# Thirty-two more tokens by gathered rows, dense products of 352 columns, and eight U tiles per head

## The chip, the core and the metric

The kernel runs on one core of one Trainium2 chip. The metric is the device time of one execution in microseconds. The kernel before took 4857.84 us, the median of three runs (4854.54 to 4858.23).

## The reference

One transformer block for 512 tokens of 2048 features, all in fp32: a state space mixer and a gated linear recurrence, mixed and added to `x`, then a layer of experts, then a final norm. The change lies in the experts:

```
s = einsum('thpd,hpkd->thpk', (h @ w_q), sub_keys)       # 8 heads, 2 halves, 128 keys
s1, i1 = top_k(s[:, :, 0], 16);  s2, i2 = top_k(s[:, :, 1], 16)
top_s, pos = top_k(s1[..., :, None] + s2[..., None, :], 16)
idx = (128 * i1 + i2) at pos;    gate = softmax(top_s)
act = gelu(einsum('td,tkd->tk', x, u[idx]))              # 128 experts of 16384 per token
out = einsum('tk,tkd->td', gate * act, v[idx])
```

## The kernel before

Most of the work is products of a stationary 128x128 tile with up to 512 tokens. Every operand is split into a high part that TensorE multiplies exactly and a low part, the rest, so that a step of a product is three matmuls (`product`, lines 281 to 283), and a tile of 2048 by 128 takes 48 of them. Weights come through a ring of two slots: SyncE loads a tile of 1 MB (`load_tile`), ScalarE copies its high part (`split_high`, line 258), GpSimd or VectorE subtracts it to get the low part (line 263 on GpSimd, line 2238 on VectorE), TensorE multiplies. A slot of the high parts is free once TensorE is done with the tile two places earlier.

The experts are computed in two ways. For tokens 0 to 127 (`OWN`) the rows of U and V that they chose are gathered by GpSimd (`gather`, line 1743). VectorE multiplies each gathered row with the token's features and sums (a dot, `take_dot`, line 2219) and copies the sum into its column (line 2222). For the other 384 tokens (`REST`) all 16384 experts are computed densely: 128 tiles of U, one matmul group of 384 columns each, gelu on ScalarE (line 1976), and a store to memory. The gates that multiply these are built as a table for tokens 128 to 383 (`MADE`, on TensorE from one-hot rows) and by scattered adds for tokens 384 to 511 (line 1947).

`route_stage` runs 144 tiles. For each of 8 heads come two tiles of the query weights, with all 512 tokens, and two tiles of U. ScalarE copies the queries, TensorE matches them with the keys (`match`, line 2087), and VectorE finds the best 16 of each half, then of all sums, in 27 steps (`top_of` and the lines 2170 to 2185), each waiting for the one before. Six further tiles (`FREE_PAIRS`) run while the softmax is done. Then come 32 tiles with the tables of gates between them (`gate_block`), then 74 tiles. GpSimd makes the low parts up to the six free tiles and only then starts the fetches, one scattered add after each. From there VectorE makes the low parts and takes the dots, one per tile beside the tables and three per two tiles behind them. Nothing plans the order: each engine runs its list as it is written, and semaphores tie the lists together. Four slots (`SLOTS`) hold gathered rows; a fetch waits for the dot that frees its slot (`dotted`).

`output_stage` then multiplies the 384 dense tokens' weights with V, group by group, and adds the gathered rows of V for the own tokens.

GpSimd's list in this stage is, in the code:

```
split_low_all(nc, pool, ring, FIRST + 2 * FREE_PAIRS)
pool.wait_ge(own_ready, 1)
for k in range(HK):
    fetch(k)
...
    add_gates(k)
```

Of the kernel before, what the change touches and what calls it, by code (L numbers as in the profile page):

```python
# [58 lines left out]
MADE = REST - CH  # L59
VGROUP = 4  # L60
# [73 lines left out]
class Weights:  # L134
# [7 lines left out]
    def __init__(self, nc, ctx):  # L142
        self.sent_gelu = ctx.enter_context(nc.sbuf_tensor("sent_gelu", [P, 2, REST], F32, side="right"))[:]
# [8 lines left out]
    def load(self, sp, scratch, g, landed):  # L152

        sp.dma_start(self.gelu, scratch["gelu"][ds(VGROUP * g, VGROUP)].rearrange("a p t -> p a t")
                     ).then_inc(landed, 16)
        sp.dma_start(self.gate, scratch["gates"][:, :, ds(VGROUP * g, VGROUP)].rearrange("b i j t -> i b j t")  # L156
                     ).then_inc(landed, 16)
        sp.dma_start(self.gate_added, scratch["gates_added"][:, ds(VGROUP * g, VGROUP)]).then_inc(landed, 16)  # L158

    def weigh(self, vec):  # L160
        by_block = lambda x: x[:, :, 0:MADE].rearrange("p j (b t) -> p j b t", t=GT)
        vec.tensor_tensor(by_block(self.w), by_block(self.gelu), self.gate.rearrange("p b j t -> p j b t"), ALU.mult)
        return vec.tensor_tensor(self.w[:, :, MADE:REST], self.gelu[:, :, MADE:REST], self.gate_added, ALU.mult)
# [1586 lines left out]
def route_stage(nc, dram, ring, sent, h, x, norm_w, rstd, const, scratch, row_of, weight, weights, following):  # L1750
# [10 lines left out]
    with ExitStack() as ctx:  # L1761
# [4 lines left out]
        FIRST = 4 * HEADS  # L1766
        BEFORE = 2 * HEADS
# [7 lines left out]
        SLOTS = 4  # L1775
        TURN_AHEAD = 3
        LATE_PAIRS = PAIRS - FREE_PAIRS - GATE_PAIRS
# [5 lines left out]
        place = sb("place", [P, 2, OWN + MADE])  # L1783
# [8 lines left out]
        rows = x.rearrange("p (s a) t -> p s (a t)", s=SLOTS)  # L1792
        dot = sb("dot", [P, SLOTS])
        dots = sb("dots", [P, HK])
# [26 lines left out]
        added_place = carve(HK)  # L1821

# [21 lines left out]
        own_ready = sem("own_ready")  # L1844
# [6 lines left out]
        own_gelu = sem("own_gelu")  # L1851
# [4 lines left out]
        def _(sp):  # L1856
# [16 lines left out]

            load_keys(2, 0, 0)
# [4 lines left out]
            load_keys(3, 1, 1)  # L1879
            load_query(4, 1, 0)  # L1880
            ring.handover.clear(sp)
            with sp.Fori(0, HEADS - 2) as i:
                load_query(4 * i + 5, i + 1, 1)
                store(4 * i + 2, 2 * i, 0)
                load_keys(4 * i + 6, 2 * i + 2, 0)
                store(4 * i + 3, 2 * i + 1, 1)
                load_keys(4 * i + 7, 2 * i + 3, 1)
                load_query(4 * i + 8, i + 2, 0)
            load_query(FIRST - 3, HEADS - 1, 1)
            store(FIRST - 6, BEFORE - 4, 0)  # L1890
            load_keys(FIRST - 2, BEFORE - 2, 0)
            store(FIRST - 5, BEFORE - 3, 1)
            load_keys(FIRST - 1, BEFORE - 1, 1)
            load_keys(FIRST, BEFORE, 0)
            load_keys(FIRST + 1, BEFORE + 1, 1)
            store(FIRST - 2, BEFORE - 2, 0)
            load_keys(FIRST + 2, BEFORE + 2, 0)
            store(FIRST - 1, BEFORE - 1, 1)

            def turn(i, loads=2):  # L1900

                for s in range(2):
                    if s < loads:
                        load_keys(2 * i + (FIRST + 3 + s), 2 * i + (BEFORE + 3 + s), 1 - s)
                    store(2 * i + (FIRST + s), 2 * i + (BEFORE + s), s)

            for i in range(FREE_PAIRS):
                turn(i)

            def gate_block(blk, buf):  # L1910
                with sp.Fori(0, BLOCK_TURNS) as j:
                    turn(blk * BLOCK_TURNS + j + FREE_PAIRS)
# [4 lines left out]
            with sp.Fori(0, BLOCKS // 2) as b2:  # L1917
                for buf in range(2):
                    gate_block(2 * b2 + buf, buf)
            with sp.Fori(FREE_PAIRS + GATE_PAIRS, PAIRS - 2) as i:  # L1920
                turn(i)
# [6 lines left out]
            turn(PAIRS - 2, 1)  # L1928
            load_ahead(sp, ring, FIRST + 2 * PAIRS, following)
# [7 lines left out]
        def _(pool):  # L1937
            def fetch(k):

                pool.wait_ge(dotted, k + 1)  # L1940
                gather(pool, rows, dram["u_rows"], row_of, k, k % SLOTS).then_inc(gathered[k % SLOTS], 16)

# [8 lines left out]
            split_low_all(nc, pool, ring, FIRST + 2 * FREE_PAIRS)  # L1951
            pool.wait_ge(own_ready, 1)
            for k in range(HK):
                fetch(k)
                if k == 0:
                    pool.wait_ge(added_ready, 1)
                add_gates(k)

        @block.scalar
        def _(act):  # L1960
# [12 lines left out]
            def activate(n, s, turns):  # L1973
                act.wait_ge(ring.used, ring.base + n + 3)
                act.wait_ge(gelu_stored[s], 16 * turns + 16)
                nc.scalar.activation(gelu[:, s], acc[s][:, 0:REST], ACT.Gelu).then_inc(acc_read, 1)  # L1976

            with act.Fori(0, HEADS) as i:
                for s in range(2):
                    next_high(4 * i + s, 2 * i, s)  # L1980
                    act.wait_ge(ring.used, ring.base + 4 * i + (s + 3))
                    act.wait_ge(score_done, 2 * i + (s + 1))
                    nc.scalar.activation(query[:, s], acc[s][:], ACT.Copy).then_inc(acc_read, 1)
                for s in range(2):
                    next_high(4 * i + (2 + s), 2 * i + 1, s)
                    activate(4 * i + (2 + s), s, i)

            def pair(i):
                for s in range(2):
                    next_high(2 * i + (FIRST + s), i + FIRST // 2, s)  # L1990
                    activate(2 * i + (FIRST + s), s, i + HEADS)

            for i in range(FREE_PAIRS):
# [3 lines left out]
                pair(i)  # L1997
# [4 lines left out]
            def ones_of(i, b):  # L2002
# [4 lines left out]
                for g in range(GROUP):  # L2007
                    t = (i * BANKS + b) * GROUP + (OWN + g)
# [7 lines left out]
            def gate_block(blk, buf):  # L2016
                act.wait_ge(table_stored, 16 * blk + 16)
                with act.Fori(0, BLOCK_TURNS) as j:
                    i = blk * BLOCK_TURNS + j
                    for s in range(2):  # L2020
# [674 lines left out]
```

## Time and profile before

| what | value |
|---|---|
| median of three runs | 4857.84 us |
| the profiled execution | 4859.09 us |
| its span | 4857.3 us |
| mean granted TensorE clock | 0.994 |
| PE, PEld | 4780.7 us (98%), 4133.8 us (85%) |
| VectorE, ScalarE, GpSimd | 3168.6 us (65%), 1579.4 us (33%), 1316.1 us (27%) |
| moved | 928.81 MB, 191 GB/s on average |

The profile is of one execution, 1.8 us longer than its span says, since the span runs from the first to the last instruction. PE's busy time adds up matmuls whose ends are modelled and that overlap one another, so the distance between them is read from counts in a stretch of time. The routing of the heads lies between 2480 and 2790 us, the tables of gates between 2840 and 3160 us, the rest of the U tiles ends at 3784 us, and the products with V fill the time from there to the end.

### The profile page before, as it was taken

To read this page: it belongs to the slowest core of one execution; us is meant where nothing else is said; L and a number is where in the kernel's file an instruction comes from. 1 tells how busy PE (TensorE), PEld (TensorE's weight loads), DVE (VectorE), ACT (ScalarE), POOL (GpSimd) and SP (SyncE) were. 2 spreads that over 40 slices of the span, in tenths; PEclk is the share of its full clock that TensorE was granted. 3 is DMA by queue.
4 is the path that set the end of the run, shared out by engine and by line. 5 is a ranking of instruction groups with operands and counts; after the bars stand their busy time and mean duration, and the time that the engine had idled before them with its cause. 6 is when DMAs were issued, how large, how long until landed. Compare 5 with 4: busy or idle time off the path is not lost. (4 is left out here: it accounts for less than half of the span.)

```text
span 4857.3 us, 64058 instructions
## 1 busy us (share of the span) xinstructions
PE 4780.7 (98%) x23758; PEld 4133.8 (85%) x23758; DVE 3168.6 (65%) x4246; ACT 1579.4 (33%) x1534; POOL 1316.1 (27%) x549
## 2 busy tenths in 40 slices
PE   8999999999999999999999999999999899999998
PEld 6777788888888787888879999999999788888887
DVE  5676666888878501001168866667674698888888
ACT  3223333333333312212232268822222222222221
POOL 2333330000000043444434442266662111111110
PEclk9999999999999999999999999999999999999999
DMA  3233233222222334334233378799996898888885
GB/s 124 91 108 109 93 122 109 91 82 98 86 94 95 119 125 167 110 127 175 95 129 114 113 246 279 279 339 336 340 340 221 319 337 318 306 297 308 310 297 201
DMA packets 269597, 928.81 MB, mean 191 GB/s; under 512 B 38576, under 2 KB 129200, under 8 KB 191952
## 3 DMA queue, kind: packets, MB, share of 16 engines
q1 hardware_dynamic: 214224, 659.32, 38.9%
q0 software_dynamic: 55296, 268.53, 15.6%
q8 instruction: 41, 0.67, 0.1%
q14 instruction: 36, 0.29, 0.0%
HBM read 849.25 MB, written 78.51 MB: 191 GB/s over the span
## 5 line engine op out<-in xcount | busy, mean ns | idle before, releaser
L263 POOL TENSOR_TENSOR ring_low<-ring_raw,ring_high 128x2048 fp32r<-128x2048 f32 x161 | 754.3, 4685 | 2080.5 <-ACT ring_high L258 2080.5
L281 PE MATMUL rt_acc<-h_high,ring_high 128*128 128x384 f32 (+1 forms) x2304 | 790.8, 343 | 5.9 <-POOL ring_low L263 3.2
L282 PE MATMUL rt_acc<-h_low,ring_high 128*128 128x384 f32 (+1 forms) x2304 | 785.1, 341 | 0.0
L283 PE MATMUL rt_acc<-h_high,ring_low 128*128 128x384 f32 (+1 forms) x2304 | 784.9, 341 | 0.0
L258 ACT ACTIVATE ring_high<-ring_raw 128x2048 fp32r<-128x2048 f32 x337 | 644.9, 1914 | 392.1 <-PE mix_s_acc L283 126.8
L281 PEld LDWEIGHTS rt_acc<-h_high,ring_high 128*128 128x128 f32 x2304 | 433.3, 188 | 18.8 <-DVE h_low L301 5.0
L283 PEld LDWEIGHTS rt_acc<-h_high,ring_low 128*128 128x128 f32 x2304 | 433.2, 188 | 10.4
L282 PEld LDWEIGHTS rt_acc<-h_low,ring_high 128*128 128x128 f32 x2304 | 433.4, 188 | 9.4
L281 PE MATMUL hg_acc<-h_high,ring_high 128*128 128x512 f32 x1088 | 433.6, 399 | 2.1 <-DVEq L1253 1.6
L283 PE MATMUL hg_acc<-h_high,ring_low 128*128 128x512 f32 x1088 | 425.6, 391 | 0.0
L282 PE MATMUL hg_acc<-h_low,ring_high 128*128 128x512 f32 x1088 | 423.9, 390 | 0.0
L2238 DVE TENSOR_TENSOR ring_low<-ring_raw,ring_high 128x2048 fp32r<-128x2048 f32 x107 | 245.3, 2293 | 263.4 <-ACT ring_high L258 263.4
L1743 POOL DMA_INDIRECT sb_op_rows<-v_tiles,row_of x128 | 120.7, 943 | 977.1 <-DVE x_tok_back L2429 849.8
L281 PE MATMUL ssd_acc<-h_high,ring_high 128*128 128x512 f32 x896 | 357.0, 398 | 9.1 <-DVE h_low L301 5.7
L282 PE MATMUL ssd_acc<-h_low,ring_high 128*128 128x512 f32 x896 | 350.5, 391 | 0.0
L283 PE MATMUL ssd_acc<-h_high,ring_low 128*128 128x512 f32 x896 | 350.5, 391 | 0.0
L2429 DVE SCALAR_TENSOR_TENSOR x_tok_back<-sb_op_rows,own_weight,x_tok_back 128x2048 f32<-128x2048 f32 x128 | 300.4, 2347 | 0.0
L1743 POOL DMA_INDIRECT x_mid_front<-u_rows,row_of x128 | 199.3, 1557 | 353.0 <-DVE sb_rt_dot L2219 332.5
L2219 DVE CUSTOM_DVE_ANT_0 x_mid_front<-x_mid_front,sb_rt_h_tok 128x2048 f32<-128x2048 f32 x128 | 292.7, 2287 | 0.0
L2453 DVE TENSOR_TENSOR x_tok_back<-x_tok_back,op_out 128x512 f32<-128x512 f32 x384 | 261.5, 683 | 43.4 <-PE op_out L2411 40.7
L1947 POOL DMA_INDIRECT gates_added<-sb_rt_added_gate,sb_rt_added_at x128 | 241.5, 1887 | 52.8 <-issue 37.8
L1976 ACT ACTIVATE sent_gelu<-rt_acc 128x384 f32<-128x384 f32 x128 | 63.0, 493 | 560.4 <-PE rt_acc L283 560.3
(330 smaller groups left out, 9683.8 us busy)
## 6 DMA issues: line engine op xcount, KB each, us to landing
ring_raw<-u_tiles SPq DMA_DIRECT2D x128, 1024.0 KB, 5.1
ring_raw<-v_tiles SPq DMA_DIRECT2D x128, 1024.0 KB, 6.2
ring_raw<-w_hg SPq DMA_DIRECT2D x64, 1024.0 KB, 4.9
ring_raw<-w_ssd SPq DMA_DIRECT2D x48, 1024.0 KB, 6.6
ring_raw<-w_mix_s SPq DMA_DIRECT2D x32, 1024.0 KB, 5.4
ring_raw<-w_mix_h SPq DMA_DIRECT2D x32, 1024.0 KB, 4.9
gelu<-sent_gelu SPq DMA_DIRECT2D x128, 192.0 KB, 4.9
weights_gelu<-gelu SPq DMA_DIRECT2D x32, 768.0 KB, 8.2
```

Source lines behind the costliest of these rows:

```text
L258: nc.scalar.activation(ring.high[:, slot], ring.raw[:, slot], ACT.Copy).then_inc(ring.high_ready, 1)
L263: nc.gpsimd.tensor_tensor(ring.low[:, slot], ring.raw[:, slot], ring.high[:, slot].bitcast(F32), ALU.subtract).then_inc(ring.low_ready, 1)
L281: nc.tensor.matmul(out, high[:, m], x_high[:, k, tokens], start=(k == 0), stop=False, skip_group_check=True)
L282: nc.tensor.matmul(out, high[:, m], x_low[:, k, tokens], start=False, stop=False, skip_group_check=True)
L283: last = nc.tensor.matmul(out, low[:, m], x_high[:, k, tokens], start=False, stop=(k == KT - 1), skip_group_check=True)
L1743: return pool.indirect_dma_start(rows[0:OWN, slot], None, table, bass.IndirectOffsetOnAxis(ap=row_of[0:OWN, k:k + 1], axis=0))
L1947: pool.indirect_dma_start(scratch["gates_added"].rearrange("i j (t a) -> (i j t) a", a=1), bass.IndirectOffsetOnAxis(ap=added_at[:, e:e + ...
L1976: nc.scalar.activation(gelu[:, s], acc[s][:, 0:REST], ACT.Gelu).then_inc(acc_read, 1)
L2219: vec.tensor_tensor_reduce(rows[0:OWN, slot], rows[0:OWN, slot], h_tok[0:OWN], 1.0, 0.0, ALU.mult, ALU.add, dot[0:OWN, slot:slot + 1]).the ...
L2238: vec.tensor_tensor(ring.low[:, slot], ring.raw[:, slot], ring.high[:, slot].bitcast(F32), ALU.subtract).then_inc(ring.low_ready, 1)
L2429: vec.scalar_tensor_tensor(x_tok[0:OWN, 0], rows[0:OWN, slot], weight[0:OWN, ds(k, 1)], x_tok[0:OWN, 0], ALU.mult, ALU.add).then_inc(summe ...
L2453: vec.tensor_tensor(x, x, ps_out[(2 * OUTS * buf + OUTS * half + i) % BANKS][:], ALU.add).then_inc(out_added, 1)
```

## The change

- The last 32 tokens (`EXTRA`) leave the dense products of U, which have 352 columns (`DENSE`) in place of 384. The tables of gates are now for tokens 256 to 511 and the scattered adds for tokens 128 to 255. In the products with V these 32 tokens stay: their gelu is set to 1, and their gates are multiplied by the gelu of their dots before the last table of gates is made.
- Each of the 32 tokens has 128 rows to gather. They lie on all 128 partitions in four shares, so that 32 further fetches hold them (`extra_rows`), and 32 further dots (`DOTS` is 160). A few products on TensorE turn these tokens' features and spread the dots (`turn_extra`, `share_of`, `in_share`, `spread`).
- A head has two query tiles and eight U tiles (`KEYS_PER_HEAD`), so that 80 of the 144 tiles lie in the routing of heads. In it GpSimd fetches rows between the low parts (the table `FETCHES`), and VectorE takes the dots between the steps of the search (`after`, `EARLY_DOTS`): 8 in each of the first two heads, 15 in each of the other six, 106 in all. The other 54 follow beside the tables and some tiles behind them, all before the last table.
- There are three slots for rows in place of four; the fourth holds the features of the 32 tokens. Three scattered adds follow each fetch in place of one.

```diff
+EXTRA = 32
+DENSE = REST - EXTRA
+SHARES = P // EXTRA
...
-        FIRST = 4 * HEADS
-        BEFORE = 2 * HEADS
+        KEYS_PER_HEAD = 8
+        PER_HEAD = 2 + KEYS_PER_HEAD
+        FIRST = PER_HEAD * HEADS
+        BEFORE = KEYS_PER_HEAD * HEADS
...
-        SLOTS = 4
+        SLOTS = 3
...
+        DOTS = HK + EXTRA
+        EARLY_DOTS = [8, 8] + [15] * (HEADS - 2)
+        FETCHES = [[0, 0, 0, 0, 0, 0, 2, 1, 2, 3], [2, 1, 1, 1, 1, 1, 1, 0, 0, 0]]
+        FETCHES += [[2, 1, 2, 1, 2, 2, 2, 2, 1, 0]] * (HEADS - 2)
...
-            split_low_all(nc, pool, ring, FIRST + 2 * FREE_PAIRS)
-            pool.wait_ge(own_ready, 1)
-            for k in range(HK):
+            low(1)
+            low(2)
+            k = 0
+            for head in range(HEADS):
+                for t in range(PER_HEAD):
+                    low(PER_HEAD * head + t + 3)
+                    for _ in range(FETCHES[head][t]):
+                        if k % TOPK == 0:
+                            pool.wait_ge(own_ready, k // TOPK + 1)
+                        fetch(k)
+                        k += 1
...
+            for step, k in enumerate(range(k, DOTS)):
...
                 fetch(k)
...
+                while e < min(HK, 3 * step + 3):
+                    add_gates(e)
+                    e += 1
...
-            def project(n, s, tokens=slice(OWN, T)):
+            def project(n, s, tokens=slice(OWN, T - EXTRA)):
...
             project_pieces()
             turn_h()
             project(1, 1, slice(0, T))
+            turn_extra()
...
+            pe.wait_ge(spread_ready, 1)
+            nc.tensor.matmul(ps_score[0][:, 0, 0:EXTRA], spread[:], in_share[:], start=True, stop=True
+                             ).then_inc(extra_placed, 1)
...
+            def take_dot(k):
+
+                slot, turn = k % SLOTS, k // SLOTS
+                row, tok = (rows[0:OWN, slot], h_tok[0:OWN]) if k < HK else (rows[:, slot], extra_tok)
+                dve.wait_ge(gathered[slot], 16 * turn + 16)
+                dve.wait_ge(dot_kept, k + 1)
+                vec.tensor_tensor_reduce(row, row, tok, 1.0, 0.0,
+                                         ALU.mult, ALU.add, dot[:, slot:slot + 1]).then_inc(dotted, 1)
+                dve.wait_ge(dotted, k + (1 + SLOTS))
+                vec.tensor_copy(dots[:, k:k + 1], dot[:, slot:slot + 1]).then_inc(dot_kept, 1)
...
+            STEPS = 27
+
+            def after(ins, head):
+
+                chain.after(ins)
+                step[0] += 1
+                before = sum(EARLY_DOTS[:head])
+                if head > 0:
+                    dots_until(before + max(0, (EARLY_DOTS[head] - 1) * (step[0] - 4) // (STEPS - 4)))
...
+            WITH_DOTS = FIRST_LAST - 4 - FIRST_GATES
+            dots_first = dots_taken[0]
+
+            def spread_dots(n):
+
+                m = n - FIRST_GATES + 1
+                dots_until(min(DOTS, dots_first + -(-(DOTS - dots_first) * m // WITH_DOTS)))
```

How the lists of two engines read around it, first GpSimd's in the routing of heads. Before, it is a loop of two low parts (line 263), and behind the loop the fetches (line 1743) with the scattered adds (line 1947):

```order
L263 TENSOR_TENSOR ring_low<-ring_raw,ring_high 128x2048
L262 REGISTER_ALU
L263 TENSOR_TENSOR ring_low<-ring_raw,ring_high 128x2048
L269 REGISTER_ALU
L269 COMPARE_AND_BRANCH
L1743 DMA x_mid_front<-u_rows,row_of 128x2048
L1947 DMA gates_added<-sb_rt_added_gate,sb_rt_added_at 2097152x1
```

After, in the third head (the low parts are line 270, the fetches line 1750):

```order
L270 TENSOR_TENSOR ring_low<-ring_raw,ring_high 128x2048 x4
L1750 DMA x_mid_front<-u_rows,row_of 128x2048 x2
L270 TENSOR_TENSOR ring_low<-ring_raw,ring_high 128x2048
L1750 DMA x_mid_front<-u_rows,row_of 128x2048
L270 TENSOR_TENSOR ring_low<-ring_raw,ring_high 128x2048
L1750 DMA x_mid_front<-u_rows,row_of 128x2048 x2
```

One or two fetches have moved between the low parts of neighbouring tiles. VectorE's list, from the second half's scores of a head on, is before:

```order
L2167 COPY gate_table<-rt_score 128x512
L2153 MAX gate_table<-gate_table 128x8 x4
L2156 MAX_INDEX gate_table<-gate_table 128x8 x4
L2160 MATCH_REPLACE gate_table<-gate_table 128x128 x4
L2153 MAX gate_table<-gate_table 128x8 x4
```

and after, where line 2249 is a dot with the reading of its sum and line 2252 the copy of the sum:

```order
L2289 COPY gate_table<-rt_score 128x512
L2275 MAX gate_table<-gate_table 128x8 x4
L2249 ISA x_mid_front,sb_rt_dot<-x_mid_front,sb_rt_h_tok 128x2048
L2249 ISA sb_rt_dot 128x1
L2252 COPY sb_rt_dots<-sb_rt_dot 128x1
L2278 MAX_INDEX gate_table<-gate_table 128x8 x4
L2282 MATCH_REPLACE gate_table<-gate_table 128x128 x4
```

A dot with its copy has moved between most of the steps of the search.

## Rows read from the trace of the kernel before

**Rows 1.** The head of the page: span, then busy time and instructions of each engine.
```profile
span 4857.3 us, 64058 instructions
...
PE 4780.7 (98%) x23758; PEld 4133.8 (85%) x23758; DVE 3168.6 (65%) x4246; ACT 1579.4 (33%) x1534; POOL 1316.1 (27%) x549
```

**Rows 2.** Busy time by stretch (us from the start); columns in the first row.
```profile
core 0: us, PE busy (x) PEld busy (x) DVE busy (x) ACT busy (x) POOL busy (x), PEclk, DMA share, GB/s
2300.00:2400.00 100.00, 100.00 (x443) 82.80 (x442) 11.61 (x18) 21.91 (x18) 41.46 (x10) 1.00 0.28 96
2460.00:2500.00 40.00, 36.68 (x191) 32.33 (x190) 16.55 (x62) 15.54 (x17) 14.17 (x4) 0.91 0.38 124
2500.00:2640.00 140.00, 140.00 (x717) 126.18 (x716) 122.51 (x389) 42.34 (x35) 67.27 (x15) 1.00 0.33 115
2640.00:2780.00 140.00, 140.00 (x732) 127.39 (x732) 118.12 (x371) 41.13 (x35) 66.88 (x14) 1.00 0.33 113
2900.00:3000.00 100.00, 100.00 (x635) 100.00 (x634) 67.22 (x117) 80.55 (x140) 24.57 (x21) 1.00 0.78 270
3200.00:3400.00 200.00, 200.00 (x1156) 200.00 (x1155) 141.10 (x134) 55.55 (x48) 134.08 (x73) 1.00 0.95 339
```

**Rows 3.** Line 2073: the weight loads and products of 128 columns, first and last start.
```profile
L2073 PE MATMUL rt_gate<-sb_rt_ident,h_high x16: 222/274/274, 2466.3 to 2469.6; 128*128 128x128 f32 x16
```

**Rows 4.** Timeline, 2811 to 2820 us: start, us, engine, line, operation, idle before.
```profile
2811.61 0.49 ACT L1976 ACTIVATE sent_gelu<-rt_acc 128x384 f32<-128x384 f32 x1 [6.02 <-PE rt_acc L283]
2812.00 1.91 ACT L258 ACTIVATE ring_high<-ring_raw 128x2048 fp32r<-128x2048 f32 x1
...
2813.98 4.62 POOL L263 TENSOR_TENSOR ring_low<-ring_raw,ring_high 128x2048 fp32r<-128x2048 f32 x1 [3.70 <-ACT ring_high L258]
...
2819.93 0.49 ACT L1976 ACTIVATE sent_gelu<-rt_acc 128x384 f32<-128x384 f32 x1 [6.02 <-PE rt_acc L283]
```

**Rows 5.** Line 263, the low parts on GpSimd: ns min/median/max.
```profile
L263 POOL TENSOR_TENSOR ring_low<-ring_raw,ring_high x161: 4544/4603/6035, 56.8 to 2830.6; 128x2048 fp32r<-128x2048 f32 x161
```

**Rows 6.** Groups of VectorE in seven heads (2500 to 2780 us), costliest first.
```profile
L2183 DVE TENSOR_TENSOR gate_table<-gate_table 128x1024 f32<-128x1024 f32 x14 | 47.2, 3369 | 0.5
...
L2180 DVE TENSOR_TENSOR gate_table<-gate_table,sb_rt_count 128x1024 f32<-128x1024 f32 x14 | 17.2, 1226 | 0.5
...
L2170 DVE CAST gate_table<-gate_table 128x128 f32<-128x128 uint32 x7 | 9.7, 1382 | 0.2
L2172 DVE TENSOR_TENSOR gate_table<-gate_table 128x1024 f32<-128x1024 f32 x7 | 8.6, 1225 | 0.2
```

**Rows 7.** Timeline, 2638 to 2646 us: a low part between two VectorE products.
```profile
2638.89 1.23 DVE L2180 TENSOR_TENSOR gate_table<-gate_table,sb_rt_count 128x1024 f32<-128x1024 f32 x1
2639.17 5.41 POOL L263 TENSOR_TENSOR ring_low<-ring_raw,ring_high 128x2048 fp32r<-128x2048 f32 x1 [5.04 <-ACT ring_high L258]
2640.15 5.51 DVE L2183 TENSOR_TENSOR gate_table<-gate_table 128x1024 f32<-128x1024 f32 x1
```

**Rows 8.** Timeline, 173 us: a copy of 4 elements behind a low part.
```profile
173.32 4.80 POOL L263 TENSOR_TENSOR ring_low<-ring_raw,ring_high 128x2048 fp32r<-128x2048 f32 x1 [3.76 <-ACT ring_high L258]
173.57 4.57 DVE L860 COPY sb_ssd_chunk_dec<-sb_ssd_decay 128x4 f32<-128x4 f32 x1
```

**Rows 9.** Timeline, 3175 to 3181 us: two dots in a row and a fetch.
```profile
3175.25 2.28 DVE L2219 CUSTOM_DVE_ANT_0 x_mid_front<-x_mid_front,sb_rt_h_tok 128x2048 f32<-128x2048 f32 x1
...
3177.58 0.15 DVE L2222 COPY sb_rt_dots<-sb_rt_dot 128x1 f32<-128x1 f32 x1
3177.70 2.29 DVE L2219 CUSTOM_DVE_ANT_0 x_mid_front<-x_mid_front,sb_rt_h_tok 128x2048 f32<-128x2048 f32 x1
3177.82 3.03 POOL L1743 DMA_INDIRECT x_mid_front<-u_rows,row_of  x1 [4.87 <-DVE sb_rt_dot L2219]
```

**Rows 10.** Line 1743, the fetches in both their stages: ns, and us to landing.
```profile
L1743 POOL DMA_INDIRECT x_mid_front<-u_rows,row_of x128: 972/982/3036, 2835.4 to 3677.0; - x128
...
DMA to landing us min/median/max: 5.4/7.5/15.7
```

More of the change, by code:

```diff
@@ L1889, in _, with head_turn @@
[L1889 to L1900, printed above, removed]
+            def head_turn(i, last=False):
+                for t in range(PER_HEAD):
+                    n = PER_HEAD * i + t
+                    ahead = t + 3
+                    if ahead < PER_HEAD:
+                        load_keys(n + 3, KEYS_PER_HEAD * i + ahead - 2, (t + 1) % 2)
+                    elif ahead < PER_HEAD + 2 and not last:
+                        load_query(n + 3, i + 1, ahead - PER_HEAD)
+                    else:
+                        load_keys(n + 3, KEYS_PER_HEAD * (i + 1) + (t + 3 - PER_HEAD if last else 0), (t + 1) % 2)
+                    if t >= 2:
+                        store(n, KEYS_PER_HEAD * i + t - 2, t % 2)
@@ L1902, in turn @@
+            head_turn(0)
+            sp.wait_ge(extra_kept, 1)
+            for q in range(1, SHARES):
+                sp.dma_start(extra_tok[q * EXTRA:(q + 1) * EXTRA], extra_tok[0:EXTRA]).then_inc(extra_shared, 16)
+            with sp.Fori(1, HEADS - 1) as i:
+                head_turn(i)
+            head_turn(HEADS - 1, True)
+            def turn(n, loads=2):
                 for s in range(2):
                     if s < loads:
-                        load_keys(2 * i + (FIRST + 3 + s), 2 * i + (BEFORE + 3 + s), 1 - s)
@@ L2160, in top_of @@
                             ins = vec.match_replace(src(c), dst(c)[:, j:j + 8], src(c), NEG)
-                        chain.after(ins)
+                        after(ins, head)
             for head in range(PEER_HEADS):
+                step = [0]
                 for s in range(2):
@@ new lines, in _ @@
+                    after(vec.tensor_tensor(hit, hit, top_key[:, half].unsqueeze(2).to_broadcast(full),
+                                            ALU.mult), head)
+                    after(vec.tensor_reduce(chosen[:, half, :, head], hit, AX_X, ALU.add), head)
+                assert step[0] == STEPS
+                own = slice(TOPK * head, TOPK * (head + 1))
+                chain.after(vec.scalar_tensor_tensor(extra_at[0:OWN, own], chosen[0:OWN, 1, 0, head], float(KEYS),
+                                                     chosen[0:OWN, 0, 0, head], ALU.mult, ALU.add))
@@ new lines, in _ @@
+            dve.wait_ge(extra_placed, 1)
+            chain.after(vec.tensor_tensor(gate[:, T - EXTRA:T], gate[:, T - EXTRA:T], ps_score[0][:, 0, 0:EXTRA],
+                                          ALU.mult))
+            for j in range(BLOCK_TURNS):
+                gate_pair(j + LAST_BLOCK * BLOCK_TURNS, 2 * j + FIRST_LAST)
+            vec.tensor_tensor(weight[0:OWN], weight[0:OWN], dots[0:OWN, 0:HK], ALU.mult)
+            for n in range(FIRST_END, KT + KEYS):
+                if n == KT + KEYS - 2:
@@ L2264, in _ @@
-                for k in range(done, following_dots):
-                    take_dot(k, k % SLOTS, k // SLOTS)
             low(KT + KEYS + 1, 1)
-            dve.wait_ge(own_gelu, 1)
-            vec.tensor_tensor(weight[0:OWN], weight[0:OWN], dots[0:OWN], ALU.mult)
     ring.base += KT + KEYS
```

330 lines of the change are left out of this document (195 added, 135 removed).

## The prediction

> **What bounds the kernel now.** The head of the page comes first: TensorE is busy for 4780.7 of 4857.3 us [rows 1], so time is won by taking work from it, and lost where another engine makes it wait. Since busy times of matmuls overlap, their distance is read from the stretches. Where all have 512 columns, 443 fit in 100 us, one per 0.2257 us; where all have 384, 1156 fit in 200 us, one per 0.1730 us [rows 2]. The granted clock is 1.00 in both, which is the level of 2.4 GHz. In the routing of heads TensorE has no idle time (140.00 of 140) and VectorE is busy for 118 to 123 of 140 us [rows 2].
>
> Next comes what a tile of U waits for. ScalarE starts the gelu of one tile at 2811.61, then its high part ends at 2813.91, GpSimd's low part at 2818.60, and the next gelu starts at 2819.93 [rows 4]. So the low part is ready 7.0 us after TensorE gave the slot free, in a turn of 8.3 us.
>
> Last, how GpSimd and VectorE stand to each other. A low part that began inside a product of VectorE took 5.41 us where 4.60 is usual [rows 5, 7]; the next product, which takes 1.23 us alone, as its like in line 2180 does [rows 6], took 5.51 us and ended 1.1 us behind the low part [rows 7]. A copy of 4 elements that began 0.25 us into a low part took 4.57 us and ended with it [rows 8]. A fetch that began 0.12 us into a dot took 3.03 us in place of 0.98 and ended behind it [rows 9, 10]. Whichever of the two comes first, the other stands still until it is done. Before the change, the dots and the low parts of GpSimd never meet: the fetches start where GpSimd has made its last low part.
>
> **The narrower products.** 128 columns are worth 0.2257 - 0.1730 = 0.0527 us, so 32 are worth 0.0132 us. With 48 matmuls in each of 128 tiles this is 6144 x 0.0132 = **81 us less**. That weight loads allow it is seen from products of 128 columns, each with a load of its own: 16 pairs (line 2073, and 2074 behind it) start between 2466.3 and 2469.6 us, one per 0.11 us [rows 3], well under the 0.1598 us that 352 columns want. PEld is busy for 200 of 200 us beside the 384 columns [rows 2]. The Trainium skill (Perfetto Trace Analysis, Identifying the Most-Contended Engine) takes the busy share of weight loads as the measure of how near TensorE is to its roofline; by it nothing is left here and this term would be 0. The row with 0.11 us decides for 81.
>
> **A head after the change.** TensorE's work is two query tiles of 48 x 0.2257 = 10.8 us, eight U tiles of 48 x 0.1598 = 7.7 us, and 16 short products for the match at 0.11 us: 21.7 + 61.4 + 1.8 = **84.8 us**. The low part, ready after 7.0 us, now has 0.7 us to spare in a turn of 7.7, and the fetches of the tile before stand ahead of it in GpSimd's list.
>
> Against that stands what GpSimd and VectorE must do one after the other:
> - Ten low parts of 4.60 us [rows 5]: 46.0 us.
> - The search of a head: 122.51 + 118.12 us of VectorE for seven heads [rows 2], 34.4 us each. In it line 2183 comes twice with a mean of 3.37 us where its like takes 1.23 [rows 6]; the 4.3 us between are waiting, and 30.1 us of work are left.
> - Fifteen dots, 2.45 us from start to start with the reading and the copy [rows 9]: 36.8 us.
>
> If nothing overlapped, a head would take 46.0 + 30.1 + 36.8 = 112.9 us. If all overlapped that may, only the low parts, the dots and the five products of two inputs (lines 2172, 2180, 2183 [rows 6], 6.1 us) would stand in one row: 88.9 us. Both are above 84.8. Between them lie 24.0 us of steps that run beside a low part without harm, 22 of them, 1.1 us each. The first dot comes behind the sixth step, so one low part is covered whole (4.6 us). The other nine find VectorE either in a dot or in a step. Dots make up 36.8 of the 66.9 us of its work, 55%. A low part that waits for a dot starts when the dot ends, and then the copy behind the dot waits for the low part; nothing overlaps. The copy has one element and the row shows one of four, but it is the nearest, so I take it to wait. The other 45% overlap about one step: 9 x 0.45 x 1.1 = 4.5 us. I take 112.9 - 9.1 = 103.8 us, which is 19.0 more than TensorE wants. For the six heads with 15 dots: **114 us more**, with 25 (6 x 4.1) and 169 (6 x 28.1) as ends.
>
> That a dot and a low part exclude each other is shown by no row, since they never meet; the rows show it for other products with a low part, and for a dot with a fetch. The Trainium skill (SBUF — State Buffer, Who interferes with whom) says that a VectorE instruction with two inputs in SBUF and a GpSimd instruction that reads SBUF exclude each other for their whole length; the dot has two such inputs.
>
> **The rest.** The eight dots of the first head stand behind its search and those of the second among its steps: 46.0 + 30.1 + 8 x 2.45 = 95.7 us in a row, and about 84 with the overlap, so nothing. But the first fetches of the second head wait for dots whose rows were fetched last; one landing, 7.5 us [rows 10], say **8 us more**. The turn of the 32 tokens' features is 32 products at 0.11: **3.5 us**. Behind the heads, the second dot waits for a fetch that stands behind three scattered adds, and VectorE's one-hot rows and low part stand behind that dot; about one landing, **7.5 us**, with 0 as the other end. Before the last table, TensorE waits for the gelu of the dots, the spread and the handovers: three short operations like the gelu of 0.49 us [rows 4], **1.5 us**. The 54 later dots are 1.2 per tile. Beside the tables VectorE was busy for 67 of 100 us with about one per tile and behind them for 141 of 200 with one and a half [rows 2]; there they stay hidden. The gelu of the own tokens, which stood behind the last tile, now lies earlier, beside products.
>
> **The sum**, against the profiled execution's 4859.1 us: 4859.1 - 81 + 114 + 8 + 3.5 + 7.5 + 1.5 = 4912.6. That execution is 1.3 us above the median, so I predict **4911 us**.
>
> **The rivals.**
> - *The dots are hidden.* VectorE's work in a head is 66.9 of 84.8 us, so if dots and low parts run side by side there is room: 4911 - 114 = **4797 us, faster**. For it: the dot's row shows only that it holds off a fetch. If they do exclude each other and pack without loss, 25 us come on top, 4822. The point from which it is decided is a head of 84.8 + 81 / 6 = 98 us; below that the change wins, small terms aside. Chance 27%.
> - *The transfers.* A head has 25 transfers of 1.05 MB and eight stores, 27.8 MB. At the 339 GB/s of the busiest stretch, where the share is 0.95 [rows 2], this is 82 us of 84.8, so on average they fit. A tile with two fetches moves 3.1 MB, 9.3 us in a turn of 7.7; six of them in a head, if none is made up for, cost 9.8 us a head, 59 us in all. With dots hidden this gives **4856 us, no change**. Against it: landings of 7.5 us with tiles and dots at once [rows 10]. Chance 8%.
> - *Weight loads bound.* The first term is 0, a head of TensorE is 89.9 us and loses 13.9: 4859.1 + 83 + 20.5 - 1.3 = **4961 us**. Rows 3 speak against it. Chance 3%.
>
> **How the numbers follow.** My forecast has 62%; its own range is 4850 to 4975. Above its middle lies the end without overlap (169 in place of 114), and the clock: in a stretch where TensorE was busy for 36.68 of 40 us the granted clock was 0.91, partly the level of 1.2 GHz [rows 2], so waits in every tile may cost more than their length. The range of 4800 to 4965 leaves out about one in ten on each side. About 0.2%, 10 us, is what a measurement of this kernel can tell from no change. Faster by more: 27%, all of the first rival; within: 8%; slower: 65%.
>
> **What would show it.** In the changed profile, 384-column rows should give way to 352 columns at 0.160 us apart. In the heads TensorE should idle several us per head, waiting for GpSimd's low part, and GpSimd for the dots; a head should be near 104 us from one match to the next. Dots or their copies should have means well above 2.29 and 0.15 us there, ending with low parts, and low parts means above 4.6. If TensorE is as busy as before, or dots keep 2.29 us among the low parts, the main step is wrong.

## The result, and the profile after

The changed kernel takes **5002.09 us** (median of 4 runs, 5000.44 to 5006.4); the kernel before takes 4858.03 us on the same chip (4 runs, 4854.54 to 4858.46). The ratio is 1.0300, interval 1.0282 to 1.0317. It is slower, as forecast, but by 144 us where 53 were forecast, and outside the range.

The head of the page of the changed kernel (profiled time 5002.61 us), beside [rows 1]:

```profile
span 5000.5 us, 63521 instructions
PE 4770.0 (95%) x23794; PEld 4106.1 (82%) x23794; DVE 3326.7 (67%) x4320; ACT 1575.5 (32%) x1534; POOL 1632.1 (33%) x629
```

TensorE is busy about as long as before, in a span 143 us longer. With the same narrower products alone (e5 below) it is busy for 4703.3 us, so, as an estimate, some 67 us of its busy time here come from the lower clock. Its added idle time is in two stages. The stretches (busy us of each engine with its instructions, then clock, DMA share and GB/s; beside [rows 2]) show two heads, two pieces of the stage of the tables, and what follows up to the last table:

```profile
2778.00:2880.00 102.00, 88.98 (x492) 83.50 (x491) 95.54 (x145) 25.61 (x22) 70.56 (x26) 0.95 0.76 271
2880.00:2983.00 103.00, 90.84 (x498) 85.24 (x497) 96.70 (x158) 25.62 (x22) 73.19 (x26) 0.95 0.73 269
3312.00:3520.00 208.00, 171.25 (x1078) 169.54 (x1079) 118.75 (x212) 131.55 (x225) 160.68 (x81) 0.91 0.74 232
3520.00:3735.00 215.00, 182.24 (x1108) 179.55 (x1107) 123.20 (x184) 115.61 (x183) 177.56 (x94) 0.93 0.80 261
3735.00:3922.00 187.00, 185.83 (x1177) 185.54 (x1177) 94.02 (x98) 77.33 (x96) 17.14 (x11) 1.00 0.64 233
```

**The heads.** TensorE stands idle for 12 to 13 of 103 us, and the clock is at 0.95, between its two levels of 1.2 and 2.4 GHz. VectorE is busy for 94% of a head, where it was 84 to 88% before. The waits from 2490 to 3312 us (total, times, longest) name both sides:

```profile
POOL x_mid_front L1750 <- DVE sb_rt_dot L2249: 124.4, 44, 4.6
PE rt_acc L288 <- POOL ring_low L270: 81.8, 30, 5.5
```

The timeline of VectorE and of GpSimd at 3027 us (start, us, engine, line, operation) shows what no row of before could, a dot that meets a low part:

```profile
3027.86 4.61 POOL L270 TENSOR_TENSOR ring_low<-ring_raw,ring_high 128x2048 fp32r<-128x2048 f32 x1 [0.31 <-ACT ring_high L265]
3034.90 0.96 POOL L1750 DMA_INDIRECT x_mid_front<-u_rows,row_of  x1 [2.43 <-DVE sb_rt_dot L2249]
...
3028.16 6.46 DVE L2249 CUSTOM_DVE_ANT_0 x_mid_front<-x_mid_front,sb_rt_h_tok 128x2048 f32<-128x2048 f32 x1
```

The low part ends at 3032.47. The dot behind it ends at 3034.62, 2.15 us later, about its own length of 2.29: it stood still until then. Of the 106 early dots 32 take over 2.6 us. The low parts are a little longer too: the longest takes 6.725 us, where it was 6.035 [rows 5], and their mean in the heads (2490 to 3100 us) is 4.95, where it was 4.81 (2500 to 2780). The copies of the dots are not. Lines 270, 2249 and 2252 (ns min/median/max):

```profile
L270 POOL TENSOR_TENSOR ring_low<-ring_raw,ring_high x209: 4508/4603/6725, 56.5 to 3314.4; 128x2048 fp32r<-128x2048 f32 x105
L2249 DVE CUSTOM_DVE_ANT_0 x_mid_front<-x_mid_front,sb_rt_h_tok x128: 2277/2293/6576, 2551.4 to 3540.5; 128x2048 f32<-128x2048 f32 x128
L2252 DVE COPY sb_rt_dots<-sb_rt_dot x160: 153/154/157, 2553.8 to 3805.1; 128x1 f32<-128x1 f32 x160
```

**The tables.** From 3312 to 3735 us TensorE is idle for 70 of 423 us, and its clock falls to 0.91 and 0.93. GpSimd is busy for 338. The waits there:

```profile
DVE x_mid_front L2249 <- DMA x_mid_front<-u_rows,row_of: 84.3, 19, 9.2
DVE x_mid_front L2249 <- DMA x_mid_front<-u_rows,sb_rt_extra_rows: 80.3, 14, 12.5
PE rt_gate L2182 <- DVE sb_rt_hot L2353: 52.2, 8, 11.9
POOL gates_added L1984 <- issue: 36.6, 120, 0.3
POOL gates_added L1984 <- DMA gates_added<-sb_rt_added_gate,sb_rt_added_at: 27.5, 7, 7.3
POOL x_mid_front L1750 <- issue: 13.1, 43, 0.3
```

GpSimd has no time to spare here: 338 us busy, 50 us ahead of its fetches and adds, and 27.5 us in which it waits, behind every 16 adds, until these have landed, are some 415 of the 423 us. For a dot it does not wait once.

The timeline of GpSimd from 3384, then of VectorE and of TensorE, shows one turn of that chain. An add waits 7.25 us until earlier ones have landed, so that the fetch two adds on comes only at 3388.02; then three scattered adds, and the next fetch at 3394.94. VectorE waits 9.18 us for the first fetch's rows, its one-hot rows (line 2353) stand behind the dot, and TensorE's gate products behind those:

```profile
3384.30 1.56 POOL L1984 DMA_INDIRECT gates_added<-sb_rt_added_gate,sb_rt_added_at  x1 [7.25 <-DMA gates_added<-sb_rt_added_gate,sb_rt_added_at]
...
3388.02 1.01 POOL L1750 DMA_INDIRECT x_mid_front<-u_rows,row_of  x1 [0.30 <-issue]
3389.33 1.58 POOL L1984 DMA_INDIRECT gates_added<-sb_rt_added_gate,sb_rt_added_at  x1 [0.30 <-issue]
3391.22 1.56 POOL L1984 DMA_INDIRECT gates_added<-sb_rt_added_gate,sb_rt_added_at  x1 [0.30 <-issue]
3393.08 1.55 POOL L1984 DMA_INDIRECT gates_added<-sb_rt_added_gate,sb_rt_added_at  x1 [0.30 <-issue]
3394.94 1.78 POOL L1750 DMA_INDIRECT x_mid_front<-u_rows,row_of  x1 [0.30 <-issue]
3397.03 1.58 POOL L1984 DMA_INDIRECT gates_added<-sb_rt_added_gate,sb_rt_added_at  x1 [0.30 <-issue]
3398.91 2.92 POOL L1984 DMA_INDIRECT gates_added<-sb_rt_added_gate,sb_rt_added_at  x1 [0.30 <-issue]
...
3393.55 2.29 DVE L2249 CUSTOM_DVE_ANT_0 x_mid_front<-x_mid_front,sb_rt_h_tok 128x2048 f32<-128x2048 f32 x1 [9.18 <-DMA x_mid_front<-u_rows,row_of]
...
3398.12 2.27 DVE L2359 TENSOR_TENSOR ring_low<-ring_raw,ring_high 128x2048 fp32r<-128x2048 f32 x1
...
3397.12 3.14 PE L2182 MATMUL rt_gate<-sb_rt_hot 128*128 128x128 f32 x13 [11.89 <-DVE sb_rt_hot L2353]
```

The add at 3398.91 takes 2.92 us instead of 1.56; it ends 1.44 us after VectorE's low part of 3398.12, which it met. All 128 adds have a mean of 2.18 us. With a fetch of 1.22 us (the mean of 44 in this stretch) and 0.30 us ahead of each instruction, GpSimd needs 1.22 + 3 x 2.18 + 4 x 0.3 = 9.0 us for a dot, without its waits for adds to land. At 1.2 dots a tile, of 7.7 us or of 9.5 where gate products lie between (from gelu to gelu in e1), TensorE wants one every 6.3 to 7.7 us. So a tile with one dot keeps its 9.4 us from gelu to gelu, and up to 3520 us the tiles with two dots take 16.9, 24.5, 22.9 and 18.9 us; the two longest come right behind waits of 7.25 and 6.37 us for adds to land. No run separates the adds' own time from these waits.

### The profile page after: what moved, and what is told of

Read it like the earlier page. It is cut to its first block and busy times, and to the rows that moved or that the text cites. A ratio compares the mean times of both kernels' runs of the same rounds, so it can differ in the third digit from the quotient of the medians.

```text
span 5000.5 us, 63521 instructions
## 1 busy us (share of the span) xinstructions
PE 4770.0 (95%) x23794; PEld 4106.1 (82%) x23794; DVE 3326.7 (67%) x4320; ACT 1575.5 (32%) x1534; POOL 1632.1 (33%) x629
## 5 line engine op out<-in xcount | busy, mean ns | idle before, releaser
L270 POOL TENSOR_TENSOR ring_low<-ring_raw,ring_high 128x2048 fp32r<-128x2048 f32 x209 | 997.6, 4774 | 2020.4 <-ACT ring_high L265 2019.4
L288 PE MATMUL rt_acc<-h_high,ring_high 128*128 128x352 f32 (+1 forms) x2304 | 791.4, 343 | 105.6 <-POOL ring_low L270 85.6
L289 PE MATMUL rt_acc<-h_low,ring_high 128*128 128x352 f32 (+1 forms) x2304 | 779.2, 338 | 0.0
L290 PE MATMUL rt_acc<-h_high,ring_low 128*128 128x352 f32 (+1 forms) x2304 | 777.8, 338 | 0.0
L288 PEld LDWEIGHTS rt_acc<-h_high,ring_high 128*128 128x128 f32 x2304 | 448.9, 195 | 132.9 <-issue 101.8
L2249 DVE CUSTOM_DVE_ANT_0 x_mid_front<-x_mid_front,sb_rt_h_tok 128x2048 f32<-128x2048 f32 x128 | 398.5, 3113 | 142.4 <-DMA x_mid_front<-u_rows,row_of 114.1
L1984 POOL DMA_INDIRECT gates_added<-sb_rt_added_gate,sb_rt_added_at x128 | 279.5, 2184 | 70.4 <-issue 36.6
L2034 ACT ACTIVATE sent_gelu<-rt_acc 128x352 f32<-128x352 f32 x128 | 59.5, 465 | 616.4 <-PE rt_acc L290 616.4
L2503 ACT ACTIVATE sb_op_more_high<-ring_raw 128x2048 fp32r<-128x2048 f32 x64 | 119.4, 1909 | 384.4 <-PE op_out L2549 357.5
L290 PEld LDWEIGHTS hg_acc<-h_high,ring_low 128*128 128x128 f32 x1088 | 204.2, 188 | 44.2
```

The costliest lines, as they stand in the source:

```text
L270: nc.gpsimd.tensor_tensor(ring.low[:, slot], ring.raw[:, slot], ring.high[:, slot].bitcast(F32), ALU.subtract).then_inc(ring.low_ready, 1)
L288: nc.tensor.matmul(out, high[:, m], x_high[:, k, tokens], start=(k == 0), stop=False, skip_group_check=True)
L289: nc.tensor.matmul(out, high[:, m], x_low[:, k, tokens], start=False, stop=False, skip_group_check=True)
L290: last = nc.tensor.matmul(out, low[:, m], x_high[:, k, tokens], start=False, stop=(k == KT - 1), skip_group_check=True)
L1984: pool.indirect_dma_start(scratch["gates_added"].rearrange("i j (t a) -> (i j t) a", a=1), bass.IndirectOffsetOnAxis(ap=added_at[:, e:e + ...
L2249: vec.tensor_tensor_reduce(row, row, tok, 1.0, 0.0, ALU.mult, ALU.add, dot[:, slot:slot + 1]).then_inc(dotted, 1)
```

## The experiments

Each experiment has a kernel before of its own beside it (medians of 4853.7 to 4856.7 us). The table divides each profiled span at two copies of scores, read from the timeline: a head (from the first copy of the third head to that of the eighth, by five), and the rest (from the first copy of the eighth to the end).

| kernel | time, us | ratio to before, interval | head, us | rest, us |
|---|---|---|---|---|
| changed kernel | 5002.1 | 1.0300 (1.0282 to 1.0317) | 104.0 | 1810.8 |
| e1, two adds a fetch | 4923.0 | 1.0138 (1.0122 to 1.0155) | 104.2 | 1738.1 |
| e2, no adds | 4903.3 | 1.0103 (1.0086 to 1.0119) | 103.9 | 1716.8 |
| e3, short early dots | 4887.0 | 1.0072 (1.0056 to 1.0089) | 85.9 | 1798.4 |
| e4, own tokens in PSUM | 4931.5 | 1.0158 (1.0141 to 1.0175) | 93.8 | 1801.8 |
| e5, kernel before with 352 columns | 4782.3 | 0.9852 (0.9836 to 0.9868) | | |
| e6, PSUM and two adds | 4850.6 | 0.9994 (0.9984 to 1.0003) | 93.2 | 1719.9 |
| e7, e6 with 13 early dots | 4910.2 | 1.0116 (1.0099 to 1.0133) | 91.4 | 1787.7 |
| e8, e6 with 11 early dots | 4946.4 | 1.0189 (1.0172 to 1.0206) | 87.6 | 1840.6 |
| **e9, e6 with one fetch moved** | **4824.7** | **0.9932 (0.9915 to 0.9948)** | 89.9 | 1711.4 |
| e10, e9 with 14 early dots | 4833.2 | 0.9955 (0.9938 to 0.9971) | 88.8 | 1726.3 |
| e11, e9 with 13, 1.5 adds | 4844.1 | 0.9974 (0.9964 to 0.9985) | 90.2 | 1726.6 |
| e12, e9 without PSUM | 4915.8 | 1.0128 (1.0111 to 1.0144) | 104.5 | 1725.1 |

### e1: two scattered adds behind a fetch

```diff
-                while e < min(HK, 3 * step + 3):
+                while e < min(HK, 2 * step + 2):
                     add_gates(e)
                     e += 1
+            for e in range(e, HK):
+                add_gates(e)
```

> Two scattered adds behind each fetch instead of three; the 20 left over follow after the last fetch. Theory (GpSimd's list sets the stage of the tables: fetch 1.3 us and three adds of about 2.5 us with their turns are 8.8 to 9.6 us for each dot, where VectorE wants one in 7.7 us): a step becomes about 6.3 us, the dots no longer wait for their rows, TensorE in the stage of the tables goes from 171 busy of 208 us to over 200, and the time from 5002 us to 4890 to 4930. Rival (the rows land late because the transfers are full): the same rows are moved, VectorE's waits for u_rows stay at about 85 us and the time within 15 us of 5002. The heads stay at 103 us each under both.

Measured: 4922.97 us, 79 less; the heads are as long as before, and 72.7 us of the gain lie behind the first score copy of the eighth head. The stretches of e1 in the tables, and VectorE's waits for rows there (3309 to 3740 us):

```profile
3309.00:3517.00 208.00, 198.72 (x1310) 197.59 (x1309) 147.82 (x263) 160.98 (x275) 159.41 (x81) 0.98 0.87 296
3517.00:3667.00 150.00, 150.00 (x977) 150.00 (x977) 104.69 (x142) 90.26 (x138) 110.82 (x59) 1.00 0.91 318
...
DVE x_mid_front L2251 <- DMA x_mid_front<-u_rows,row_of: 22.2, 5, 7.6
DVE x_mid_front L2251 <- DMA x_mid_front<-u_rows,sb_rt_extra_rows: 22.0, 8, 5.9
```

The same rows are moved, faster (296 to 318 GB/s where it was 232 and 261), and the waits for them fall from 164.6 to 44.2 us. The transfers were not full: they were asked for too late. GpSimd's list, with what it waits for, is the cause.

### e2: no scattered adds

```diff
-                while e < min(HK, 3 * step + 3):
-                    add_gates(e)
-                    e += 1
...
-            for done in added:
-                sp.wait_ge(done, 16 * TOPK)
```

> Leaves out the 128 scattered adds and SyncE's wait for them, so the gates of the chunk that they serve are not made. Theory (GpSimd's list): no better than the kernel with two adds by more than 15 us, since one fetch and two adds already fit between two dots; 4880 to 4920 us. Rival (the adds hurt through their transfers of single numbers or by VectorE's two-input operations holding GpSimd, not by their place in its list): clearly below the kernel with two adds, by 30 us or more.

Measured: 4903.33 us, 20 less than e1, between what both expected. VectorE waits for no rows in the tables at all. Now it is GpSimd that waits for dots (3307 to 3740 us):

```profile
POOL x_mid_front L1750 <- DVE sb_rt_dot L2244: 273.4, 40, 9.0
```

So two adds a fetch still cost about 20 us, against 99 for three. That the adds' transfers slow the rows is not the cause: from 3330 to 3700 us rows land 6.3 us after their fetch in the changed kernel (median of the 25 whose landing the trace has), and 8.1 us after it in e2 (of 51). What is left is the adds' time in GpSimd's list; whether the last 20 us are all that, the run doesn't tell.

### e3: short early dots

```diff
                 dve.wait_ge(dot_kept, k + 1)
+                if k < sum(EARLY_DOTS):
+                    row, tok = row[:, 0:64], tok[:, 0:64]
                 vec.tensor_tensor_reduce(row, row, tok, 1.0, 0.0,
```

> The 106 early dots read 64 of their 2048 columns, so most of these products is left out; fetches, copies and waits stay. Theory (VectorE's dots, by their length and by what they hold on GpSimd, make a head 103 us): a head falls to TensorE's own 85 us, six times 18 us less, 5002 to about 4890 us. Rival (the fetched rows and the eight tiles of a head fill the transfers, or the fetches on GpSimd delay the low parts): the heads stay at 98 us or more and the time over 4965 us.

Measured: 4887.04 us, and 85.9 us a head, where TensorE's own was put at 84.8. Two heads in a stretch each:

```profile
2657.00:2829.00 172.00, 171.14 (x994) 162.77 (x994) 106.76 (x314) 51.26 (x45) 125.51 (x50) 1.00 0.82 322
2829.00:3001.00 172.00, 171.53 (x996) 162.98 (x995) 105.61 (x314) 51.48 (x46) 125.96 (x50) 1.00 0.82 322
```

All fetches and all eight tiles are still moved, at 322 GB/s, and TensorE hardly waits. So the transfers, and the fetches' own time on GpSimd, cost the heads next to nothing here; the dots do. This run takes away both their time on VectorE and what they hold on GpSimd; e4 parts the two.

### e4: own tokens in PSUM for the early dots

The four banks that the gate products use later become one tensor, the two turns change places, and the own tokens' features stay in it through the heads.

```diff
-        ps_gate = [ps(f"gate{i}", [P, T]) for i in range(BANKS)]
+        gate_banks = ps("gates", [P, BANKS, T])
+        ps_gate = [gate_banks[:, i] for i in range(BANKS)]
...
-            turn_h()
+            turn_extra()
             project(1, 1, slice(0, T))
-            turn_extra()
+            turn_h()
...
+                if k < sum(EARLY_DOTS):
+                    tok = gate_banks[:].rearrange("p a t -> p (a t)")
                 dve.wait_ge(gathered[slot], 16 * turn + 16)
```

> The early dots read the own tokens from PSUM, where the turn leaves them, so that they have one input from SBUF and not two. Theory (a dot with two inputs from SBUF and a low part on GpSimd exclude each other: dots of 6.5 us behind low parts, low parts of 4.77 us instead of 4.55): the early dots all take about 2.3 us, VectorE's list of a head falls from 97 to some 85 us and the heads to 85 to 90 us, 4890 to 4930 us in all. Rival (VectorE's list is too long by itself, or an operation with one input from PSUM is slower or holds GpSimd as well): heads of 98 us or more, 4970 us or more.

Measured: 4931.53 us, 71 less, just above what the theory gave; 93.8 us a head, longer than its 85 to 90 and shorter than the rival's 98. The early dots, and one that lies inside a low part:

```profile
L2252 DVE CUSTOM_DVE_ANT_0 x_mid_front<-x_mid_front,rt_gates x106: 2276/2287/2292, 2548.0 to 3213.9; 128x2048 f32<-128x2048 f32 x106
...
2786.86 5.21 POOL L270 TENSOR_TENSOR ring_low<-ring_raw,ring_high 128x2048 fp32r<-128x2048 f32 x1 [1.94 <-ACT ring_high L265]
...
2789.06 2.29 DVE L2252 CUSTOM_DVE_ANT_0 x_mid_front<-x_mid_front,rt_gates 128x2048 f32<-128x2048 f32 x1
```

No early dot is held any more (longest 2.292 us, where it was 6.576), so the exclusion is shown; what still made 93.8 us was not.

### e5: 352 columns alone

```diff
-            def project(n, s, tokens=slice(OWN, T)):
+            def project(n, s, tokens=slice(OWN, T - 32)):
```

This is made in the kernel before; the U products of the last 32 tokens are left out.

> The kernel before with its U products over 352 columns instead of 384, nothing else; the products of the last 32 tokens are left out. Theory (the first term of the forecast: 6144 matmuls at 0.1598 instead of 0.1730 us): 81 us less than before, 4765 to 4790 us. Rival (what else is busy beside the products sets the pace there, the transfers at 0.9 of their share, the weight loads or VectorE with GpSimd): less than half of it, over 4815 us.

Measured: 4782.32 us, 72 less than before (by the interval 64 to 80), where 81 was the term. A stretch with 352-column products alone:

```profile
3400.00:3600.00 200.00, 200.00 (x1243) 200.00 (x1242) 152.47 (x143) 59.85 (x52) 163.35 (x80) 1.00 1.00 369
```

1243 products in 200 us are one per 0.1609 us, where the term had 0.1598; 6144 x (0.1730 - 0.1609) = 74 us. Weight loads are busy for 200 of 200 us and still the products came closer together. The Trainium skill (Perfetto Trace Analysis, Identifying the Most-Contended Engine) names that share, beside MFU, as what tells how near TensorE is to its roofline; here it was 200 of 200 at 384 columns already [rows 2], and 72 us were to be had. By that share alone there was nothing to win, and the measurement decides.

### e6: both repairs

The edits of e1 and e4 together.

> Own tokens in PSUM for the early dots, and two scattered adds behind a fetch. Theory (two separate losses, one in the heads and one in the stage of the tables): the gains add, 5002 less 79 less 71, 4840 to 4865 us, no longer measurably slower than before. Rival (one list delays the other, so that a gain in the heads is paid back among the tables): over 4880 us.

Measured: 4850.58 us; 5002.09 - 79 - 71 is 4852. The losses are separate and add up. Nothing is lost against the kernel before, nor gained.

### e7 and e8: 13 and 11 early dots

```diff
-        EARLY_DOTS = [8, 8] + [15] * (HEADS - 2)
+        EARLY_DOTS = [8, 8] + [13] * (HEADS - 2)
...
-        FETCHES += [[2, 1, 2, 1, 2, 2, 2, 2, 1, 0]] * (HEADS - 2)
+        FETCHES += [[1, 1, 1, 1, 2, 2, 2, 1, 1, 1]] * (HEADS - 2)
```

(e8: 11, and `[1, 1, 1, 1, 2, 1, 1, 1, 1, 1]`.)

> As the kernel with both, but 13 early dots in each of the six steady heads instead of 15, so 66 dots instead of 54 beside the tables. Theory (what is left in the heads is the length of the lists: each dot less takes 2.4 us from VectorE and about 1.4 us from GpSimd): heads of 94 us fall to 88 to 90 and the time to 4815 to 4835 us. Rival (GpSimd's list among the tables is full with 66 fetches and 128 adds): no less than the kernel with both, 4850 us or more.

> As before it with 11 early dots in a steady head and 78 among the tables. Theory: heads of 85 to 87 us, bounded by TensorE alone, and 4795 to 4820 us. Rival (GpSimd's list among the tables is over full: 78 fetches of 1.3 us and 128 adds of 2.2 to 2.5 us in some 430 us): TensorE waits there again and the time is above that of 13 early dots.

Measured: 4910.20 and 4946.44 us. Both theories fall, and both rivals hold. The heads do get shorter (91.4 and 87.6 us), but the rest grows by 68 and 121 us. A stretch in the tables of e8, and waits there:

```profile
3290.00:3520.00 230.00, 179.87 (x1112) 176.29 (x1113) 148.33 (x247) 142.20 (x243) 197.87 (x93) 0.90 0.82 274
...
DVE x_mid_front L2254 <- DMA x_mid_front<-u_rows,row_of: 93.9, 18, 12.0
PE rt_gates L2185 <- DVE sb_rt_hot L2358: 57.2, 10, 12.2
```

GpSimd is busy for 198 of 230 us, and the picture is that of the changed kernel: a dot moved out of the heads comes back as a fetch in a list that is full.

### e9: one fetch moved

In e6 TensorE still waits 4.05 us at the turn from one head to the next. GpSimd's timeline ahead of that product shows a low part of the next head that stands behind two fetches, each waiting for a dot, the first of them behind a VectorE instruction (line 2305) that itself waited for a low part:

```profile
2900.47 4.61 POOL L270 TENSOR_TENSOR ring_low<-ring_raw,ring_high 128x2048 fp32r<-128x2048 f32 x1
2907.74 0.95 POOL L1750 DMA_INDIRECT x_mid_front<-u_rows,row_of  x1 [2.66 <-DVE sb_rt_dot L2254]
2910.36 1.86 POOL L1750 DMA_INDIRECT x_mid_front<-u_rows,row_of  x1 [1.67 <-DVE sb_rt_dot L2254]
2912.24 4.82 POOL L270 TENSOR_TENSOR ring_low<-ring_raw,ring_high 128x2048 fp32r<-128x2048 f32 x1
...
2901.07 4.08 DVE L2305 TENSOR_SCALAR gate_table<-gate_table 128x64 uint32<-128x64 uint32 x1
...
2917.20 0.79 PE L288 MATMUL rt_acc<-h_high,ring_high 128*128 128x512 f32 x1 [4.05 <-POOL ring_low L270]
```

```diff
-        FETCHES += [[2, 1, 2, 1, 2, 2, 2, 2, 1, 0]] * (HEADS - 2)
+        FETCHES += [[2, 1, 2, 1, 2, 2, 1, 2, 1, 1]] * (HEADS - 2)
```

> The kernel with both (own tokens in PSUM, two adds a fetch), with one of the two fetches behind the low part of a head's seventh tile put behind that of the tenth instead; 15 early dots a head stay. Theory (the 4.0 us that TensorE waits at the turn from one head to the next, and its half clock after that, come from two fetches that wait for dots while the next head's first low part stands behind them in GpSimd's list): the 4.0 us gap goes in each of six heads, with the slow stretch behind it 5 to 7 us a head, 4850 to 4808 to 4825 us. Rival (VectorE's list of a head is the bound at 93 us, the gap only shows it): heads stay at 92 us or more, time within 10 us of 4850.

Measured: **4824.66 us**, 0.9932 of before (0.9915 to 0.9948), the fastest kernel here whose dots and adds are complete. TensorE's waits for low parts from 2600 to 3330 us, and a stretch of the heads:

```profile
PE rt_acc L288 <- POOL ring_low L270: 14.7, 18, 2.5
...
2846.00:3024.00 178.00, 173.70 (x991) 164.02 (x991) 171.92 (x315) 51.04 (x44) 125.75 (x50) 0.99 0.82 310
```

The gap of 4.05 us is gone (the longest wait is 2.5), and the clock is at 0.99. VectorE is now busy for 172 of 178 us; the heads are 4 us from those of e3. That VectorE's list is next is not shown: e11, with two dots fewer in a head, has heads of 90.2 us.

### e10 and e11: fewer early dots and fewer adds

```diff
-        EARLY_DOTS = [8, 8] + [15] * (HEADS - 2)
+        EARLY_DOTS = [8, 8] + [14] * (HEADS - 2)
...
-                while e < min(HK, 2 * step + 2):
+                while e < min(HK, 7 * (step + 1) // 4):
```

(One early fetch a head less; e11: 13, two fetches less, and `3 * (step + 1) // 2`.)

> As that, with 14 early dots a head (60 among the tables) and 1.75 adds a fetch. Theory (GpSimd's list among the tables is what decides: 60 fetches of 1.3 us and 105 adds of 2.5 us are 340 of 430 us): no new waits there, heads 1 to 2 us shorter than with 15 dots, 4800 to 4820 us. Rival (the landing of the rows limits the dots among the tables, not the adds): 20 us or more above the kernel with 15.

> 13 early dots a head (66 among the tables) and 1.5 adds a fetch; the run with 13 and two adds took 4910 us. Theory (GpSimd's list): 66 fetches of 1.3 and 99 adds of 2.5 us are 333 us instead of 406, so the tables lose little and the time is 4805 to 4830 us. Rival (landing of the rows): 4880 us or more.

Measured: 4833.24 and 4844.05 us, 13 and 14 us above what the theories gave. e11 is 36 us below its rival's 4880. e10 is 9 us above e9, where its rival had 20 or more and the theory a gain, so it decides for neither. Beside e7 (13 early dots, two adds, 4910.20) e11 has the moved fetch and fewer adds, and the rest is 61 us shorter: 66 late dots can be had where adds make room. But e9 stays the best: in e10 the five heads are 1.1 us shorter each and the rest is 15 us longer, so a late dot costs more than an early one saves.

### e12: the moved fetch without PSUM

The edits of e1 and e9 alone; the early dots read SBUF again.

> Two adds a fetch and the moved fetch, but the early dots read the own tokens from SBUF as in the changed kernel: what is missing against the best kernel so far (4825 us) is PSUM alone. Theory (the two inputs from SBUF are a loss of their own, by dots and low parts that exclude each other): heads of 100 us or more, 4895 to 4925 us, within some 20 us of the kernel with two adds alone (4923). Rival (the order of the fetches was what held the heads, and PSUM only hid it): heads under 92 us and 4850 us or less.

Measured: 4915.75 us, and heads of 104.5 us. Moving the fetch does nothing for the heads as long as dots and low parts exclude each other; PSUM alone is worth 91 us beside it.

## Why the prediction failed

**What held.** A head was put at 103.8 us and is 104.0; the loss of the heads at 114 + 8. Against e3 it is 9.0 us in the first two heads, 90.4 in the next five, and, taken as one more of these, some 18 in the eighth, 117 in all. That dots and low parts exclude each other was argued from other products; the dot of 6.46 us and e4 show it, and the heads of e4 are 10 us shorter. The Trainium skill (SBUF — State Buffer, Who interferes with whom) says too that an instruction with at most one input in SBUF, outside the two-port modes, does not contend; 106 dots of at most 2.292 us agree.

**What was off but small.** 352 columns are worth 72 us, not 81 (e5). The turn of the 32 tokens was put at 3.5 us by products of 128 columns [rows 3]; its 32 products start between 2486.2 and 2488.0 us, one per 0.06, so it takes some 1.9 us. And one link inside the head was wrong: the copy behind a dot was taken to wait for the low part, by a row with four elements [rows 8]. It never does, 153 to 157 ns in all 160. That 103.8 was met all the same is partly luck. The sum did not have the fetches that wait for dots ahead of low parts (124.4 us of GpSimd's time in the rows above; 3.3 us a head in e9, with PSUM). And it put all 19.0 us down to waiting, where TensorE waits 12 to 13 us and some 5 more are products at the lower clock (0.95 of 103 us).

**The step that failed** is the last of "The rest": *"about one landing, 7.5 us, with 0 as the other end"* for the start of the tables, and *"there they stay hidden"* for the 54 later dots. The third add behind each fetch costs 72.7 us and all three cost 94.0, by the rests of this kernel, of e1 and of e2. VectorE's busy share was weighed, GpSimd's list was not. Only the first fetch's three scattered adds were looked at, and not the 125 behind them. The rows of before had what was needed: from 3200 to 3400 us GpSimd made 73 instructions in 134.08 us, fetch and add in turn [rows 2], 1.84 us each. Four of them for a dot, with 0.30 us ahead of each as in the rows above, are 8.6 us, more than the 6.3 to 7.7 that 1.2 dots a tile leave. And each late row holds the one-hot rows behind its dot, TensorE with them, and then the clock. e1 takes back 79 us with one number in a line.

**The sum again**, by spans: 4780.0 (e5) + 1.9 (turn) + 117 (heads) + 94.0 (three adds instead of none) = 4992.9, of 5000.5. The 8 us left, among them the wait ahead of the last table (1.2 us for the spread, where 1.5 was said), were not taken apart. The rivals by transfers and by weight loads were no cause (e3, e5).

## What to carry to other kernels

When work is moved from one stage to another, make a list per engine and per stage of all that stands in it, also of the small transfers that an engine issues for someone else, and compare its length with the bounding engine's turn; a busy share of another engine says nothing of it. Where two engines exclude each other as here, try a place in PSUM for one operand before anything is reordered: of the two repairs of the heads, the order of fetches was worth 26 us with PSUM, and without it 7, which the intervals of e1 and e12 do not tell from nothing. And look for what stands ahead of the instruction that the bounding engine waits for next: one fetch in another place of a list decided between no gain and 0.7%.

## What was not expected of the hardware

- A scattered add on GpSimd takes 1.56 us alone and mostly 2.7 to 3.0 us where it meets VectorE's low part or a dot, both with two inputs in SBUF, ending 1.44 us behind it (3398.91 above). So, as the one fetch of [rows 9] let suspect, not only arithmetic on GpSimd is held, but also the making of an indirect transfer.
- A VectorE instruction with one input of 64 integers a partition (line 2305 in e6, 0.19 us at its shortest) took 4.08 us inside a low part and ended 0.07 us behind it, while a copy of one element (0.154 us) passed every time. Few elements and one input do not say which one is held.
